# One block: the first feed-forward input products of a transformer stack in a seven-product block scheme

## Chip, cores, metric

One core of a Trainium2 chip runs the whole kernel. The metric is the device time in microseconds of one execution; the kernel before takes 3463.16 us (median of 3 runs, 3461.78 to 3463.73).

## The reference

Two blocks of two layers each are applied to 512 latent and 256 context tokens of width 1024 (768 tokens together). The change touches one stage, the input product of the feed-forward net of the first layer of the first block, where both token groups are computed:

```python
def modulate(x, g, shift, scale):
    return rmsnorm(x, g) * (1 + scale) + shift

def swiglu(h, w_in, w_out):
    g, u = jnp.split(h @ w_in, 2, axis=-1)
    return (jax.nn.silu(g) * u) @ w_out
...
        h = h + g1 * y
        h = h + g2 * swiglu(modulate(h, norm2_g[l], sh2, sc2), ffn_w_in[l], ffn_w_out[l])
        if need_ctx:
            hc = hc + cg1 * yc
            hc = hc + cg2 * swiglu(modulate(hc, norm2_g[l], csh2, csc2), ffn_w_in[l], ffn_w_out[l])
```

Everything is float32. `w_in` is 1024 x 5632 (2816 gate and 2816 up columns), `w_out` is 2816 x 1024. The shifts, scales and gates of later layers come from products with `ada_w` of a small vector.

## The kernel before

Tokens lie along the free dimension, features on the 128 partitions, in chunks of 128: the input has DC = 8 chunks, the hidden layer HC = 22. A float32 product is made in three matmuls of a reduced-precision float32 kind, so every operand is split: `high` is the operand rounded, `low` the rest, and high x high, high x low and low x high are added in PSUM. For the tokens, `x_r` holds the high and `a_r` the low parts. For the weights the ring `ringA` (four slots of 128 x 1024, one chunk's eight blocks) is filled by SyncE from `streamA`; POOL writes the high part into the ring `ringB_r`, which this stage has free, and the low part over `ringA` (`split`, two instructions of 1024 elements, lines 573 and 576).

The stage `ffn_in0` is a loop of 11 turns. Each takes two gate and two up chunks: per chunk 8 blocks x 3 parts x 2 halves of the 768 tokens = 48 matmuls of 384 columns (line 680). ScalarE applies silu to the gate, VectorE multiplies it with the up chunk in PSUM (line 2493) and writes `hidden`, which is kept whole in SBUF, in the arena. In every turn there is also one group of modulation rows: 16 short matmuls of `ada_rows` (line 789) on four tiles of `streamC`, that SyncE loads into `ringC` (2 MB a group; `load_C`, line 463), a copy on ScalarE and a fold on TensorE (line 797) for VectorE to add. Group 12 to 22 are in the turns, 23 stands behind the stage.

Each engine has its own program and runs it in order; only semaphores bind them. SyncE's queue in a turn is: two tiles of ringA, the four of ringC, two tiles of ringA. A slot's load waits for `readA`, which TensorE raises with a chunk's last matmul; a group of ringC waits for `readC`, raised by the rows of the group before. Ahead of the stage stands the norm: a spread of 1/rms over the partitions, then for each of 8 chunks a scaling on VectorE (line 2382), the shift on ScalarE that writes `x_r` (line 1779) and the low part on VectorE (line 2304); TensorE takes the chunks as they come. Behind it stands `out_product` (line 813) with `w_out`: for each hidden chunk ScalarE writes the high part (line 1853), VectorE the low part (line 2416), TensorE does 24 matmuls. x, which was spilled to DRAM, comes back in the background.

## Time and profile before

| | |
|---|---|
| median of 3 runs | 3463.16 us |
| span of the profiled execution | 3462.0 us |
| its own time | not given apart; the three runs are 3461.78, 3463.16, 3463.73 us |
| PE busy | 3294.3 us, 95% |
| DVE, ACT, POOL busy | 1884.6, 1162.7, 1087.0 us |
| mean granted TensorE clock | 0.974 of full |
| the stage, first to last matmul | 446.4 to 839.2 us |

The span is first to last instruction. PE is TensorE, PEld its weight loads, DVE VectorE, ACT ScalarE, POOL GpSimd, SPq the issues of SyncE. A busy PE is not PE at its peak, since matmuls overlap; idle time of an engine that is not the bottleneck costs nothing.

### The profile page before, as it was taken

The numbers are of one execution on the slowest core, as the hardware profiler recorded it, in microseconds if no ns is written. First come the engines' busy times: TensorE is split into PE (matmuls) and PEld (weight loads), VectorE is DVE, ScalarE is ACT, GpSimd is POOL, SyncE is SP. The second block draws the span as 40 slices with busy tenths as digits, with TensorE's granted clock in tenths as the row PEclk, the third lists the DMA queues.
The fourth block names the chain that finished last, engine by engine and source line by source line (L and its number), as shares of the span: only waits on it lengthen the run. The fifth ranks groups of instructions, "written<-read, shape, count | busy, mean of one in ns | idle before, by whom it ended". The sixth has DMA issues, their size and how long they took to land.

```text
span 3462.0 us, 54094 instructions
## 1 busy us (share of the span) xinstructions
PE 3294.3 (95%) x21348; PEld 2904.8 (84%) x21348; DVE 1884.6 (54%) x2950; ACT 1162.7 (34%) x1886; POOL 1087.0 (31%) x832
## 2 busy tenths in 40 slices
PE   6998999999998988999999999999999998899998
PEld 5876899999996666777799999999999698788876
DVE  4545520001336665022848878787887765565667
ACT  3444221111213452101243434334343232455542
POOL 3331644545553216676910000000000061212225
PEclk8999999999999998999999999999999997999999
DMA  6222232324221014445321111111111221111112
GB/s 259 89 86 110 80 126 98 139 103 148 71 86 33 29 50 146 176 165 189 105 90 48 48 54 53 53 48 44 48 40 37 98 73 56 48 44 41 48 67 79
DMA packets 83010, 294.73 MB, mean 85 GB/s; under 512 B 8208, under 2 KB 10256, under 8 KB 81936
## 3 DMA queue, kind: packets, MB, share of 16 engines
q1 hardware_dynamic: 76096, 274.30, 22.9%
q10 hardware_dynamic: 6736, 17.83, 1.3%
q8 instruction: 139, 2.28, 0.3%
q14 instruction: 39, 0.32, 0.0%
HBM read 275.32 MB, written 16.78 MB: 84 GB/s over the span
## 4 chain that ended last, share of the span: by engine, by line
PE 68%; DVE 14%; issue 5%; DVEq 4%; POOL 4%; ACT 2%; POOLq 2%; DMA 1%; SPq 0%; ACTq 0%
PE ps L680 28%; PE ps L813 13%; PE ps L1494 4%; POOL ringA_r L576 2%; PE ps L1532 2%; DVE arena L2723 2%; DVEq L2714 2%; POOLq L574 2%; DVE arena L2713 2%; DVE rstd L2729 2%; DVE arena L2719 2%; PE ps L789 2%; DVE arena L2710 1%; PE ps L1143 1%; PE ps L1594 1%
## 5 line engine op out<-in xcount | busy, mean ns | idle before, releaser
L573 POOL TENSOR_TENSOR ringB_r<-ringA,consts 128x1024 fp32r<-128x1024 f32 (+1 forms) x270 | 399.6, 1491 | 1777.1 <-DVE arena L2798 1021.7
L680 PE MATMUL ps<-x_r,ringA_r 128*128 128x384 f32 (+1 forms) x2616 | 735.7, 350 | 3.3 <-DVE rstd L2729 2.4
L680 PE MATMUL ps<-x_r,ringB_r 128*128 128x384 f32 (+1 forms) x2616 | 724.7, 346 | 11.7 <-DVE a_r L2304 9.2
L680 PEld LDWEIGHTS ps<-x_r,ringB_r 128*128 128x128 f32 x2616 | 476.2, 189 | 40.4 <-issue 20.7
L576 POOL TENSOR_TENSOR ringA_r<-ringA,ringB_r 128x1024 fp32r<-128x1024 f32 (+1 forms) x270 | 500.2, 1864 | 27.6 <-issue 0.4
L680 PEld LDWEIGHTS ps<-x_r,ringA_r 128*128 128x128 f32 x2616 | 466.5, 189 | 30.9 <-DVE rstd L2729 6.0
L680 PE MATMUL ps<-a_r,ringA_r 128*128 128x384 f32 x1472 | 374.6, 335 | 0.0
L813 PE MATMUL ps<-a_r,ringB_r 128*128 128x384 f32 (+1 forms) x1376 | 341.5, 357 | 17.7 <-DVE a_r L2416 8.0
L2493 DVE TENSOR_TENSOR arena<-arena,ps 128x768 f32 (+1 forms) x44 | 36.1, 821 | 575.5 <-PE ps L680 366.6
L680 PE MATMUL ps<-a_r,ringB_r 128*128 128x384 f32 (+1 forms) x1144 | 344.0, 355 | 0.0
L813 PEld LDWEIGHTS ps<-a_r,ringB_r 128*128 128x128 f32 x1376 | 251.6, 191 | 38.8 <-DVE a_r L2416 13.9
L680 PEld LDWEIGHTS ps<-a_r,ringA_r 128*128 128x128 f32 x1472 | 266.3, 188 | 0.0
L2416 DVE TENSOR_TENSOR a_r<-arena,a_r 128x768 fp32r<-128x768 f32 (+1 forms) x120 | 163.7, 1402 | 187.3 <-ACT a_r L1853 187.2
L680 PEld LDWEIGHTS ps<-a_r,ringB_r 128*128 128x128 f32 x1144 | 211.2, 189 | 13.1
L813 PE MATMUL ps<-a_r,ringA_r 128*128 128x384 f32 (+1 forms) x688 | 206.2, 356 | 0.0
L1853 ACT ACTIVATE a_r<-arena 128x768 fp32r<-128x768 f32 (+1 forms) x120 | 83.4, 733 | 275.7 <-PE ps L813 268.4
L624 POOL TENSOR_TENSOR x_r<-ringA,consts 128x256 fp32r<-128x256 f32 x64 | 37.2, 613 | 344.1 <-DVE arena_r L2871 286.1
L1494 PE MATMUL ps<-arena_r 128*128 128x256 f32 (+1 forms) x768 | 141.8, 310 | 2.3 <-DVE arena_r L2857 1.5
L2416 DVE TENSOR_TENSOR arena_r<-arena,arena_r 128x768 fp32r<-128x768 f32 (+1 forms) x64 | 108.3, 1730 | 51.0 <-ACT arena_r L1853 50.7
L813 PEld LDWEIGHTS ps<-a_r,ringA_r 128*128 128x128 f32 x688 | 128.1, 191 | 8.9
L1494 PEld LDWEIGHTS ps<-arena_r 128*128 128x128 f32 x768 | 119.4, 188 | 12.7 <-issue 2.3
L2723 DVE TENSOR_TENSOR arena<-arena 128x768 f32<-128x768 f32 x112 | 107.5, 960 | 30.6 <-PE ps L1293 18.4
(382 smaller groups left out, 5653.2 us busy)
## 6 DMA issues: line engine op xcount, KB each, us to landing
ringA<-streamA SPq DMA_DIRECT2D x232, 512.0 KB, 3.5
arena<-streamC SPq DMA_DIRECT2D x136, 512.0 KB, 6.8
ringB<-streamB SPq DMA_DIRECT2D x100, 512.0 KB, 3.5
x_scratch<-x ACTq DMA_DIRECT2D x8, 1024.0 KB, 7.0
x<-x_in SPq DMA_DIRECT2D x2, 3072.0 KB, 12.2
x<-x_scratch SPq DMA_DIRECT2D x3, 2048.0 KB, 10.8
a<-streamC SPq DMA_DIRECT2D x8, 512.0 KB, 12.5
x_scratch<-x ACTq DMA_DIRECT2D x2, 1536.0 KB, 7.3
```

What stands on the lines that cost most here:

```text
L573: nc.gpsimd.tensor_tensor(high_r[:, high_slot, t], ring[:, slot, t], ones[:, 0:1].broadcast_to([P, n]), ALU.mult)
L574: pool.drain()
L576: last = nc.gpsimd.tensor_tensor(ring_r[:, slot, t], ring[:, slot, t], high_r[:, high_slot, t].bitcast(F32), ALU.subtract)
L680: mm = nc.tensor.matmul(ps[:, bank + half, 0:tn], wk, src[:, k, t], start=k == 0 and i == 0, stop=k == DC - 1 and i == 2)
L789: mm = nc.tensor.matmul(ps[32 * j:32 * j + 32, b, at:at + 256], spad[:, vec, 2 * t + k, :], ring[:, t, k, r * 256:(r + 1) * 256], start=t ...
L813: mm = nc.tensor.matmul(ps[:, 2 * n + half, 0:tn], w, src[:, t], start=k == 0 and i == 0, stop=k == nk - 1 and i == 2)
L1494: mm = nc.tensor.matmul(out, w, src, start=start and i == 0, stop=stop and i == 2, skip_group_check=True)
L1532: mm = nc.tensor.matmul(ps[:, 7, :], w, src[:, k, 0:LAT], start=k == 0 and i == 0, stop=k == DC - 1 and i == 2)
L1853: nc.scalar.activation(out_ring(name, p, chunk.shape[-1])[0], chunk, ACT.Copy).then_inc(sem("out_high"), 1)
L2416: TT(low, chunk, high.bitcast(F32), ALU.subtract).then_inc(sem("out_low"), 1)
L2713: TT(halves(H["ql"][:, p, :], h), halves(B["q"], h), P_queries, ALU.mult).then_inc(sem("hg_lvl"), 1)
L2723: TT(P_queries, P_queries, both_ways(P_, h, T - 1, h, True), ALU.mult)
```

## The change

The gate chunk j and the up chunk j together are a 2 x 2 block matrix: rows gate and up, columns the two halves of the 1024 inputs (A11, A12 in the gate's tile, A21, A22 in the up's). The tokens are one too: rows the two halves of the inputs (chunks 0 to 3 and 4 to 7), columns the `left` and `right` 384 tokens. Seven products P1 to P7 of such blocks take the place of eight (Winograd's form). A product is 4 blocks x 3 parts = 12 matmuls of 384 columns into one PSUM bank. Four of them (P5, P6, P3, P7) take a sum of weight blocks and three (P5, P6, P4) a sum of token blocks. Weight sums are made by VectorE for every j, each from the one before; then ScalarE rounds, POOL subtracts: `weight_sum`, `weight_high`, `weight_low`, 512 elements each, in the five slots of ringB, which now hold the high and low part of one product's weights. A slot is free when the product five places earlier has been read. Token sums are made once, in the opening: POOL makes three (and one over a), ScalarE rounds them, VectorE makes the low parts. What the products give is put together by VectorE and ScalarE in `gates` and `ups` (C11, U4, C12, C22), with PE waiting for three of the steps per pair. P4 of pair j runs behind P1 of pair j + 1.

The token sums lie where `hidden` chunks 0 to 11 were. So these 12 are stored to DRAM, one per pair, from `gates`, and are read back in one transfer of 12 chunks when the products are done; the out product begins with the chunks 12 to 21 (`hidden_at`; w_out's rows are turned round on the host to suit). Rows of `streamC`: groups 12 and 13 are in the opening, 14 in pair 0, and 15 to 23 in the even pairs 2 to 18, before P2. None is left behind the stage.

Many semaphores of other stages are merged into shared ones, without a change of what waits for what. `FREE` grows by 256 elements a partition. The core of the diff (helpers for places and counts, the four parts of the norm and the DVE's waits are cut):

```diff
+PAIRS = HC
+STORED = 12
+PRODUCTS = [(p, j) for j in range(PAIRS) for p in (("P1", "P2", "P5", "P6", "P3", "P7") if j == 0 else
+                                                   ("P1", "P4-", "P2", "P5", "P6", "P3", "P7"))] + [("P4-", PAIRS)]
+PRODUCTS = [("P4", j - 1) if p == "P4-" else (p, j) for p, j in PRODUCTS]
+PLACE = {pj: n for n, pj in enumerate(PRODUCTS)}
+BANK = {"P1": 0, "P6": 0, "P7": 0, "P4": 0, "P2": 1, "P5": 2, "P3": 3}
+SUMS = ("P5", "P6", "P3", "P7")
+ROWS_AT = {2 * i + 2: 15 + i for i in range(9)}
...
-        FREE = 24832
+        FREE = 25088
+        hid_dram = nc.dram_tensor("hid_scratch", (P, STORED, T), F32).ap()
...
+        sums_high, sums_low = (v[:, 0:24 * HALF].rearrange("p (o c n) -> p o c n", o=2, c=4) for v in (arena_r[:], arena_r[:]))
+        sums_high, sums_low, sums = sums_high[:, 0], sums_low[:, 1], \
+            arena[:, 12 * HALF:24 * HALF].rearrange("p (c n) -> p c n", c=4)
+        left, right = slice(0, HALF), slice(HALF, T)
+        def tokens_of(p, c):
+            if p in ("P5", "P6", "P4"):
+                at = ("P5", "P6", "P4").index(p) * HALF
+                return sums_high[:, c, at:at + HALF], sums_low[:, c, at:at + HALF]
+            c, t = {"P1": (c, left), "P2": (c + 4, left), "P3": (c + 4, right), "P7": (c, right)}[p]
+            return x_r[:, c, t], a_r[:, c, t]
...
+        def weight_source(p, j):
+            gate, up = ringA[:, 2 * j % RA, :], ringA[:, (2 * j + 1) % RA, :]
+            if p in SUMS:
+                return ringB[:, place(p, j), LAT:D]
+            return {"P1": gate[:, 0:LAT], "P2": gate[:, LAT:D], "P4": up[:, LAT:D]}[p]
+        def weight_parts(p, j):
+            return ringB_r[:, place(p, j), 0:LAT], ringB_r[:, place(p, j), LAT:D]
...
+            def load_pair(j):
+                for t in range(START_A["ffn_in0"] + 2 * j, START_A["ffn_in0"] + 2 * j + 2):
+                    load_A(t // RA, t % RA)
+            def stream_pairs():
+                for j in range(PAIRS):
+                    if j == 2:
+                        load_C(13)
+                        load_C(14)
+                    load_pair(j)
+                    if j - 1 in ROWS_AT:
+                        load_C(ROWS_AT[j - 1])
+                    if 2 <= j < STORED + 2:
+                        sp.wait_ge(sem("wi_made"), made("right", j - 2))
+                        sp.dma_start(hid_dram[:, j - 2, :], gates[:, (j - 2) % 3, :]).then_inc(sem("hidden_out"), 16)
+                first = START_A["ffn_out0"] // RA
+                for s in range(RA):
+                    load_A(first, s)
+                sp.wait_ge(sem("wi_read"), len(PRODUCTS))
+                sp.wait_ge(sem("hidden_out"), 16 * STORED)
+                sp.dma_start(hidden[:, 0:STORED, :], hid_dram).then_inc(sem("hidden_out"), 16)
+                with sp.Fori(first + 1, first + COUNT["ffn_out0"][0] * COUNT["ffn_out0"][1] // RA) as g:
+                    for s in range(RA):
+                        load_A(g, s)
...
+            def weight_low(p, j):
+                n = PLACE[p, j]
+                pool.wait_ge(sem("wi_high"), n + 1)
+                if p in SUMS:
+                    pool.wait_ge(sem("wi_sum"), 4 * j + (2, 3, 3, 4)[SUMS.index(p)])
+                high, low = weight_parts(p, j)
+                nc.gpsimd.tensor_tensor(low, weight_source(p, j), high.bitcast(F32), ALU.subtract).then_inc(sem("wi_low"), 1)
+                if p == "P4":
+                    pool.drain()
+                    pool.sem_inc(readA, 2)
+            def token_sums(c):
+                sub = ALU.subtract
+                b11, b12, b21, b22 = a[:, c, left], a[:, c, right], a[:, c + 4, left], a[:, c + 4, right]
+                t1, t2, t4 = (sums[:, c, i * HALF:(i + 1) * HALF] for i in range(3))
+                pool.wait_ge(sem("a_high"), DC * SPLIT.index(1) + 2 * c + 2)
+                nc.gpsimd.tensor_tensor(t1, b12, b11, sub)
+                pool.drain()
+                nc.gpsimd.tensor_tensor(t2, b22, t1, sub)
+                nc.gpsimd.tensor_tensor(b12, b22, b12, sub)
+                pool.drain()
+                nc.gpsimd.tensor_tensor(t4, b21, t2, sub).then_inc(sem("wi_tokens"), 1)
+            def wi_products():
+                pool.wait_ge(readA, readA_after("even_out", 1, RA - 1))
+                for n, (p, j) in enumerate(PRODUCTS):
+                    weight_low(p, j)
+                    if n == 2:
+                        token_sums(0)
+                    if n == 4:
+                        for c in range(1, 4):
+                            token_sums(c)
...
+                def product(p, j, cs=range(4)):
+                    w_high, w_low = weight_parts(p, j)
+                    bank = 4 * (j % 2) + BANK[p]
+                    if cs[0] == 0:
+                        pe.wait_ge(sem("wi_low"), PLACE[p, j] + 1)
+                        if p == "P1" and j >= 2:
+                            pe.wait_ge(sem("wi_made"), made("left", j - 2))
+                        elif p == "P6":
+                            pe.wait_ge(sem("wi_made"), made("C11", j))
+                        elif p == "P7":
+                            pe.wait_ge(sem("wi_made"), made("U4", j))
+                        elif p == "P4":
+                            pe.wait_ge(sem("wi_made"), made("C22", j))
+                        elif p == "P3" and j in ROWS_AT:
+                            pe.wait_ge(sem("wi_mod"), ROWS_AT[j] - 11)
+                        elif p == "P3" and j >= 2:
+                            pe.wait_ge(sem("wi_made"), made("C12", j - 2))
+                    for c in cs:
+                        high, low = tokens_of(p, c)
+                        w = slice(c * P, (c + 1) * P)
+                        for i, (wk, src) in enumerate(((w_high, high), (w_high, low), (w_low, high))):
+                            mm = nc.tensor.matmul(ps[:, bank, 0:HALF], wk[:, w], src, start=p in ("P1", "P2", "P5", "P3") and c == 0 and i == 0,
+                                                  stop=c == 3 and i == 2, skip_group_check=True)
+                    return mm
+                def row_bank(j):
+                    return 4 * (j % 2) + 3
+                ada_rows(12, 0, 4)
+                for c in range(4):
+                    pe.wait_ge(sem("a_ready"), a_before(1) + 2 * c + 2)
+                    for p in ("P1", "P2", "P5", "P3"):
+                        mm = product(p, 0, [c])
+                        if c == 3 and p != "P3":
+                            mm.then_inc(sem("wi_read"), 1)
+                    if c == 0:
+                        ada_fold(12, 4, 256)
+                    elif c == 1:
+                        ada_rows(13, 0, 5)
+                    elif c == 2:
+                        ada_fold(13, 5, 256)
+                product("P6", 0).then_inc(sem("wi_read"), 2)
+                ada_rows(14, 0, 6)
+                product("P7", 0).then_inc(sem("wi_read"), 1)
+                ada_fold(14, 6, 256)
+                pe.wait_ge(sem("wi_mod"), 1)
+                for p, j in PRODUCTS[6:]:
+                    if (p, j) == ("P2", 1):
+                        pe.wait_ge(sem("wi_mod"), 2)
+                    elif (p, j) == ("P5", 1):
+                        pe.wait_ge(sem("wi_mod"), 3)
+                    if p == "P2" and j in ROWS_AT:
+                        pe.wait_ge(sem("wi_made"), made("C12", j - 2))
+                        ada_rows(ROWS_AT[j], 0, row_bank(j))
+                    elif p == "P6" and j in ROWS_AT:
+                        ada_fold(ROWS_AT[j], row_bank(j), 256)
+                    product(p, j).then_inc(sem("wi_read"), 1)
...
+            def weight_high(p, j):
+                n = PLACE[p, j]
+                if p in SUMS:
+                    act.wait_ge(sem("wi_sum"), 4 * j + SUMS.index(p) + 1)
+                else:
+                    for landed, value in pair_landed(j):
+                        act.wait_ge(landed, value)
+                if n >= RB:
+                    act.wait_ge(sem("wi_read"), n - RB + 1)
+                elif n < RA:
+                    act.wait_ge(readA, readA_after("even_out", 1, n))
+                nc.scalar.activation(weight_parts(p, j)[0], weight_source(p, j), ACT.Copy).then_inc(sem("wi_high"), 1)
...
+                norm_root(1)
+                for p, j in PRODUCTS[:RB]:
+                    weight_high(p, j)
+                for c in range(4):
+                    for k in (c, c + 4):
+                        act.wait_ge(sem("scaled"), DC * MODULATED.index(1) + 2 * c + k // 4 + 1)
+                        for t0, tn, v in pieces(T):
+                            t = slice(t0, t0 + tn)
+                            last = nc.scalar.activation(a[:, k, t], a[:, k, t], ACT.Identity, bias=mod[:, shift + k, v:v + 1])
+                        last.then_inc(sem("a_high"), 1)
+                    act.drain()
+                    if c == 0:
+                        for half in range(2):
+                            act.wait_ge(x_out[half], 16 * (SPILLS.index(1) + 1))
+                    nc.scalar.activation(x_r[:, c, left], a[:, c, left], ACT.Copy)
+                    nc.scalar.activation(x_r[:, c + 4, :], a[:, c + 4, :], ACT.Copy).then_inc(sem("wi_rounded"), 1)
+                    if c == 1:
+                        ada_copy(12, 4, 0, 12)
+                    if c:
+                        sums_rounded(c - 1)
+                sums_rounded(3)
+                ada_copy(13, 5, 0, 13)
...
+                for p, j in PRODUCTS[RB:]:
+                    if p == ("P3" if j else "P7"):
+                        left_copied(j)
+                    weight_high(p, j)
+                    if (p, j) == ("P7", 0):
+                        ada_copy(14, 6, 0, 14)
+                    elif p == "P7" and j in ROWS_AT:
+                        ada_copy(ROWS_AT[j], 4 * (j % 2) + 3, 0, ROWS_AT[j])
+                    if p == "P1":
+                        fifth_copied(j - 1)
+                        gate(j - 1, 0)
+                    elif p == "P5":
+                        gate(j - 1, 1)
+                fifth_copied(PAIRS - 1)
+                for half in range(2):
+                    gate(PAIRS - 1, half)
+                act.wait_ge(sem("wi_read"), len(PRODUCTS) - 1)
+                x_back(1)
...
+                in0, in1, op = {"P5": (a21, a22, ALU.add), "P6": (weight_source("P5", j), a11, ALU.subtract),
+                                "P3": (a12, weight_source("P6", j), ALU.subtract), "P7": (a11, a21, ALU.subtract)}[p]
+                if p in ("P6", "P3"):
+                    dve.drain()
+                TT(weight_source(p, j), in0, in1, op).then_inc(sem("wi_sum"), 1)
...
+                for what, c in ((scale, 0), (scale, 4), (scale, 1), (scale, 5), (low, 0), (scale, 2), (scale, 6), (sums_split, 0),
+                                (low, 1), (scale, 3), (scale, 7), (sums_split, 1), (low, 2), (sums_split, 2), (low, 3),
+                                (sums_split, 3)):
+                    what(c)
+                    if (what, c) == (sums_split, 1):
+                        rows_added(12, 4)
+                weight_sum("P7", 0)
+                rows_added(13, 5)
...
+                for j in range(PAIRS):
+                    if j:
+                        products(j - 1)
+                        weight_sum("P7", j)
+                    corner(j)
+                    if j in ROWS_AT:
+                        rows_added(ROWS_AT[j], 4 * (j % 2) + 3)
+                    partial(j)
+                    upper(j)
+                    if j == 0:
+                        rows_added(14, 6)
+                    if j + 1 < PAIRS:
+                        weight_sum("P5", j + 1)
+                    lower(j)
+                    if j + 1 < PAIRS:
+                        weight_sum("P6", j + 1)
+                        weight_sum("P3", j + 1)
+                products(PAIRS - 1)
+                dve.drain()
+                dve.sem_inc(sem("source_ready"), 1)
```

The order of SyncE's issues, before: in a turn's loop, the four tiles of ringC (`arena<-streamC`; one issue shown) behind two of ringA.

```order
L449 ISA [waits readA]
L449 DMA ringA<-streamA 128x1024
L448 REGISTER_ALU
L449 ISA [waits readA]
L449 DMA ringA<-streamA 128x1024
L462 ISA
L463 ISA [waits readC]
L463 DMA arena<-streamC 128x1024
```

SyncE after, from pair 2 on: `hid_scratch` is the DRAM store of a hidden chunk.

```order
L501 DMA ringA<-streamA 128x1024 [waits readA] x2
L575 DMA hid_scratch<-arena 128x768 [waits wi_made]
L501 DMA ringA<-streamA 128x1024 [waits readA] x2
L515 DMA arena<-streamC 128x1024 [waits readC] x4
L575 DMA hid_scratch<-arena 128x768 [waits wi_made]
L501 DMA ringA<-streamA 128x1024 [waits readA] x2
```

The second row of two tiles is pair 3, and the four of ringC behind it are group 15. Where TensorE uses that group, in pair 2, between P4 of pair 1 (`arena_r`, the token sums) and P2 of pair 2:

```order
L1088 MATMUL ps<-arena_r,ringB_r 128x384 [waits wi_made,wi_low]
L1088 MATMUL ps<-arena_r,ringB_r 128x384 x11
L913 MATMUL ps<-arena,spad 32x256 [waits landedC2,landedC1,landedC3,landedC0,wi_made]
L913 MATMUL ps<-arena,spad 32x256 x15
L1088 MATMUL ps<-x_r,ringB_r 128x384 [waits wi_low]
```

So the rows are loaded behind the pair after the one in which they are used. In the opening, ScalarE before had one shift per chunk, straight into `x_r`:

```order
L1762 ACTIVATE st<-st 128x6 [waits inv_ready]
L1779 ACTIVATE x_r<-a,mod 128x512 [waits scaled,x_out_first]
L1779 ACTIVATE x_r<-a,mod 128x256
L1779 ACTIVATE x_r<-a,mod 128x512 [waits scaled]
L1779 ACTIVATE x_r<-a,mod 128x256
```

And after, for the first two of the four chunk pairs: weights, shifts into `a`, roundings, then the rounded sums.

```order
L1991 ACTIVATE ringB_r<-ringB 128x512 [waits wi_sum]
L2011 ACTIVATE a<-a,mod 128x512 [waits scaled]
L2011 ACTIVATE a<-a,mod 128x256
L2011 ACTIVATE a<-a,mod 128x512 [waits scaled]
L2011 ACTIVATE a<-a,mod 128x256
L2017 ACTIVATE x_r<-a 128x384 [waits x_out_second,x_out_first]
L2018 ACTIVATE x_r<-a 128x768
L2011 ACTIVATE a<-a,mod 128x512 [waits scaled]
L2011 ACTIVATE a<-a,mod 128x256
L2011 ACTIVATE a<-a,mod 128x512 [waits scaled]
L2011 ACTIVATE a<-a,mod 128x256
L2017 ACTIVATE x_r<-a 128x384
```

The round parts now come behind two chunks' shifts, and the sums' behind two more.

## Rows read from the trace of the kernel before

**Rows 1.** The page, busy time of each engine and the chain by engine.

```profile
PE 3294.3 (95%) x21348; PEld 2904.8 (84%) x21348; DVE 1884.6 (54%) x2950; ACT 1162.7 (34%) x1886; POOL 1087.0 (31%) x832
...
PE 68%; DVE 14%; issue 5%; DVEq 4%; POOL 4%; ACT 2%; POOLq 2%; DMA 1%; SPq 0%; ACTq 0%
```

**Rows 2.** Groups of instructions by line and shape, 480 to 840 us: mean ns, idle before.

```profile
L680 PE MATMUL ps<-a_r,ringB_r 128*128 128x384 f32 x642 | 163.1, 334 | 0.0
...
L576 POOL TENSOR_TENSOR ringA_r<-ringA,ringB_r 128x1024 fp32r<-128x1024 f32 x41 | 98.3, 2397 | 5.8
...
L2493 DVE TENSOR_TENSOR arena<-arena,ps 128x768 f32 x21 | 20.0, 955 | 353.7 <-ACT arena L1813 192.5 <-PE ps L680 161.2
L789 PE MATMUL ps<-arena,spad 128*32 128x256 f32 x320 | 19.3, 382 | 0.0
```

**Rows 3.** Timeline of the weight loads near the stage's end: start, us, engine, line.

```profile
835.43 0.36 PEld L680 LDWEIGHTS ps<-x_r,ringA_r 128*128 128x128 f32 x2
...
838.55 0.36 PEld L680 LDWEIGHTS ps<-x_r,ringA_r 128*128 128x128 f32 x2
```

**Rows 4.** SyncE's DMA issues in the stage: start, us, line, number.

```profile
570.31 1.37 SPq L449 DMA_DIRECT2D ringA<-streamA  x2
571.99 2.09 SPq L463 DMA_DIRECT2D arena<-streamC  x4
579.67 27.86 SPq L449 DMA_DIRECT2D ringA<-streamA  x4
...
615.52 27.86 SPq L449 DMA_DIRECT2D ringA<-streamA  x4
```

**Rows 5.** The four ringC issues after 571.99 us: time to landing.

```profile
L463 SPq DMA_DIRECT2D arena<-streamC x4: 332/332/333, 572.0 to 573.7; - x4
...
DMA to landing us min/median/max: 5.5/6.6/7.6
```

**Rows 6.** Chain of waits, opening of the stage: start us, us, what.

```profile
442.71 1.15 DVE a L2382 x2
...
443.94 1.13 ACT x_r L1779 x2
...
445.10 1.16 DVE a_r L2304 x2
...
446.39 25.57 PE ps L680 x144
```

**Rows 7.** Groups by line and shape, 800 to 1500 us.

```profile
L1853 ACT ACTIVATE a_r<-arena 128x512 fp32r<-128x512 f32 x16 | 9.8, 629 | 20.4 <-PE ps L813 13.6 <-PE ps L906 6.8
```

**Rows 8.** Timelines of POOL and DVE, 851 to 862 us.

```profile
851.96 1.29 DVE L2416 TENSOR_TENSOR a_r<-arena,a_r 128x768 fp32r<-128x768 f32 x1 [4.42 <-ACT a_r L1853]
...
852.58 2.94 POOL L576 TENSOR_TENSOR ringA_r<-ringA,ringB_r 128x1024 fp32r<-128x1024 f32 x1
...
856.13 2.05 DVE L2416 TENSOR_TENSOR a_r<-arena,a_r 128x768 fp32r<-128x768 f32 x1 [2.87 <-ACT a_r L1853]
```

**Rows 9.** Chain of waits, end of the stage and hand-over: start us, us, what.

```profile
830.77 8.47 PE ps L680 x48
...
840.84 1.98 PE ps L789 x32
...
845.04 55.06 PE ps L813 x307
```

**Rows 10.** 1 us stretches: PE and PEld busy, then PEclk, DMA share, GB/s.

```profile
577.00:578.00 1.00, 1.00 (x8) 1.00 (x7) 0.00 (x0) 0.00 (x0) 1.00 (x1) 1.00 1.02 414
846.00:847.00 1.00, 1.00 (x6) 1.00 (x6) 1.00 (x2) 0.15 (x1) 0.00 (x0) 0.77 0.99 426
...
849.00:850.00 1.00, 1.00 (x5) 1.00 (x4) 0.00 (x0) 0.00 (x0) 0.00 (x0) 0.52 0.34 131
850.00:851.00 1.00, 1.00 (x7) 1.00 (x7) 0.00 (x0) 0.00 (x0) 0.46 (x1) 1.00 0.00 0
```

**Rows 11.** DMA issues, 480 to 840 us: KB each, median us to landing.

```profile
x<-x_scratch ACTq DMA_DIRECT2D x1, 3072.0 KB, 11.0
```

363 lines of the change are left out of this document (227 added, 136 removed).

## The prediction

> **What bounds the kernel now.** I read the page first: TensorE is busy for 95% of a span of 3462.0 us and the chain that ended last is 68% PE [rows 1]. The three timed runs have a median of 3463.16 us, 1.2 us above this span, so a change worked out against the trace is added to 3463.2. Then the stage that is changed, 446.4 to 839.2 us, in groups by line. One of its three kinds of matmul shows 642 instances with no idle time before them, while POOL, DVE and ACT each wait long in between; POOL's subtraction of 1024 elements takes 2397 ns, DVE's product of 768 elements 955 ns, and the modulation rows 320 short matmuls in 10 groups [rows 2]. So in this stage the end is set by the number of matmuls, and by nothing else. What one costs is its pitch, not its duration of 334 ns, for matmuls overlap: between the two rows of [rows 3] nine pairs of weight loads start, (838.55 - 835.43) / 18 = 0.1733 us. A turn of two hidden chunks starts every 615.52 - 579.67 = 35.85 us [rows 4]; 192 matmuls x 0.1733 = 33.3, so one set of modulation rows with its fold costs 2.6 us.
>
> **The sum, term by term.**
>
> *Fewer matmuls.* Before: 22 chunks x 8 blocks x 12 = 2112 matmuls of 384 columns. After: 22 x 7 x 12 = 1848, of the same width, each with its own load. 264 x 0.1733 = -45.8 us. The rows and folds are the same 12 groups; two of them fall into the opening in the new kernel, where one did and one stood in the hand-over, so I take 0 for them.
>
> *Is the inside of the stage still free of waits?* One pair of chunks is seven products of 2.08 us = 14.6 us. Per pair DVE gets four weight sums (512 elements, some 0.65 us at the rate of 955 ns for 768) and six operations of 384 (0.5 each), 5.6 us; ACT seven roundings of 512 at 629 ns [rows 7] and four operations of 384 (0.5), 6.4 us; POOL seven subtractions of 512 at half of 2397, 8.4 us. All fit in 14.6. A weight may be made as soon as the product five places earlier is read, and needs 0.65 + 0.63 + 1.2 = 2.5 us on three engines against four products, 8.3 us, of lead. The results that PE waits for (C11 before P6, U4 before P7, C22 before P4) each have one product, 2.08 us, in between, against one DVE operation of 0.5. I find no wait there; if the engines were 1.5 us later each time the cover would be gone.
>
> *The modulation rows.* This is the term that decides. PE reads group 15+i before product P2 of pair 2i+2, nine times. Before, the four tiles of a group were issued a turn ahead: issued at 571.99, needed after 600 [rows 4]. Now SyncE has them behind the two tiles of the pair after, and these wait until POOL has made the low half of P4 of pair 2i+1. Count from the end of P5 of that pair, the product that releases P4's slot: ACT copies P5 (0.5), takes the gate (0.5), rounds P4 (0.63), POOL subtracts (1.2), with four handings-over of under 0.1: 3.1 us, and SyncE issues. Then two tiles and four tiles flow. The trace has exactly this burst: two ringA issues from 570.31, four ringC issues from 571.99 [rows 4], the last one issued at 573.7 and landed at most 7.6 us later, 581.3 [rows 5]; 11.0 us from the first issue, at 414 GB/s with the engines full [rows 10]. So the rows' weights are there 14.1 us after the end of P5; PE comes for them five products later (P6, P3, P7, P1, P4), 10.4 us. PE waits 3.7 us, and since all that is queued behind on PE waits too, nothing catches up. With contention on the chain I take 3.9: 9 x 3.9 = +35 us. Bounds: 2 us each if the issues, now without the loop's register work, land 2 us sooner; 5.5 us if the chain is 1.5 us slower: +18 to +50.
> The Trainium skill's page "DMA: Bandwidth & Descriptors", section Specifications, puts what HBM gives one core at about 358 GB/s; this case's row shows 414. By the page the burst of 3.1 MB would take 8.8 us of flow for 7.6, and the term would be 9 x 5.1 = +46; the measurement decides.
>
> *The clock after such a wait.* After the hand-over, where PE stood for most of 839.2 to 845.0 [rows 9], the granted clock fell within the stretch 846 to 847, stayed at half (1.2 GHz for 2.4) in 849 to 850 and was whole again from 850 [rows 10]: some 3.5 us at half speed, 1.6 us lost. Nothing before shows a lone wait of 3.9 us in otherwise full work, so 0 to 1.6 each; I take 1.3: +12 (0 to +14).
>
> *The opening.* Before: from the spread of the norm to the first matmul four steps, 442.71 to 446.39, and then 144 matmuls in 25.57 us [rows 6], 24.95 by the pitch: work flows as if begun at 447.0, 4.3 us after the start. Now every chunk pair c needs: DVE scales two chunks (1.15 each), ACT shifts them (1.13 each) and rounds (0.5 + 0.85), POOL makes four token sums (4 x 0.9 + two drains = 3.9), ACT rounds the sums (1.25 + 0.5), DVE subtracts 384 + 768 + 1152 + 384 elements (3.4). In the orders shown above, DVE first has three weight sums (2 us); chunk 0 comes to PE at 15 us, 1 at 21.5, 2 at 26, 3 at 29.5; with its 12 matmuls PE is at 31.6 having done 48, worth 8.3. Flow as if begun at 23.3: +19. DVE's and POOL's operations with two SBUF inputs also slow each other: DVE's 768 took 1.29 and 2.05 us, POOL's 1024 2.94, where they met [rows 8], against 0.955 and 2.4. POOL and DVE meet here all the time, so I add 3: +22 (range +18 to +28). Behind it ScalarE loads a table and copies group 14 in front of the weights of pair 1: +1.5.
> The Trainium skill's page "SBUF — State Buffer", section Who interferes with whom, says that a VectorE operation with two SBUF inputs and a GpSimd one exclude each other and the loser stands still for the whole instruction. The trace agrees where they met (2.05 - 0.955 = 1.1 us lost by DVE). By it, POOL's 16 token sums and 5 subtractions (21 us) and DVE's 16 two-input operations and 3 sums (16 us) cannot overlap and the opening ends 37 us after the first of them; the term would be +26.
>
> *The hand-over.* Before, 839.24 to 845.04 with the rows of group 23 in it [rows 9], then the half clock. Now after the last product DVE makes two products of 384 (0.5 each) and the first low half (0.96), some 2.7 us, and the rows are gone from it: -3, the half clock kept. One fold less at the end of the next stage, -0.3.
>
> *The detour through DRAM.* 12 stores of 393 KB, one per pair, find the DMA engines idle for most of a turn and are not waited for. At the end 4.7 MB come back beside x's 3.1 MB (3072 KB in 11.0 us) [rows 11]: 7.9 MB at 414 GB/s = 19 us, then the fifth weight tile 1.3 us and its split on POOL 4.3 us, 25 us after the last product. PE comes for that tile after six chunks of 24 matmuls, 25 us, plus 2.7: no wait. The reloaded chunks are wanted at about 30 us. 0, at most +4.
>
> Sum: -45.8 + 35 + 12 + 22 + 1.5 - 3.3 = +21.4. 3463.2 + 21.4 = 3484.6 us.
>
> **Rivals.**
> *The rows do not wait* (the tiles land in time, because SyncE runs ahead of what I read or the burst is faster): no 35 and no 12, -25.6, 3437.6 us. For it: every other part of the inside is covered. Against: a burst of this very shape took 11.0 us, and would have to take 7. This is the case on the other side.
> *They wait half as long and the clock holds:* -45.8 + 18 + 22 + 1.5 - 3.3 = -7.6, 3455.6 us.
> *Slower still:* DVE, POOL and ACT hinder each other all through, the chain to P4 takes 1.6 us more (9 x 1.6 = 14) and the opening +26: +39, 3503 us. For it: [rows 8]. Against: POOL has a full 6 us free per pair.
> *The reload is late:* the fifth tile lands behind both big loads and is missed by 4 us and a fallen clock: +6 on the forecast, 3490 us. For it: the lead and the need differ by 3 us only.
>
> **How the numbers follow.** The forecast 0.53, rows not waiting 0.16, half as long 0.12, slower still 0.13, late reload 0.06. A measurement here tells a change from none at about 0.2%, 7 us. Faster by more: 0.16 + half of 0.12 = 0.22. Slower by more: 0.53 + 0.13 + 0.06, less 0.03 of the forecast's lower tail, 0.69; the rest, 0.09, is no change. The forecast's own range is 3468 (waits of 2.4 us, no clock falls) to 3498. The range to hold the time 8 times in 10 reaches from 3446, which takes in the half-waits, to 3503.
>
> **What the profile of after would show.** Matmuls of the stage 1848 at 0.173 us; PE's waits led by the modulation rows waiting for streamC, nine of some 4 us, each followed by a stretch at half clock; the first product's matmuls 13 to 16 us after the spread, with gaps up to 32; from there to the end of the stage some 380 us; a hand-over under 3 us. If the rows' wait is missing or under 2 us, or PE waits for POOL's low halves inside the pairs, the forecast is wrong.

## The result, and the profile after

The changed kernel is slower, as forecast. Its median over 4 runs is 3494.1 us (3490.4 to 3497.0), against 3462.5 us (3460.3 to 3463.7) for the kernel before in the same series. The ratio is 1.0094, with a 95% interval of 1.0081 to 1.0107: +31.6 us. The forecast was 3484.6. The profiled execution took 3490.4 us with a span of 3488.1, that is 26.1 above the span before. The traces account for these 26 us; the median lies 5.5 us further.

The page of the changed kernel, its TensorE row and its chain by engine:

```profile
PE 3262.4 (94%) x21084; PEld 2867.9 (82%) x21084; DVE 2043.3 (59%) x3148; ACT 1261.7 (36%) x2101; POOL 1119.2 (32%) x914
...
PE 63%; DVE 15%; issue 5%; POOL 4%; DVEq 4%; DMA 3%; ACT 3%; POOLq 2%; SPq 1%; ACTq 0%
```

TensorE has the 264 instructions fewer that the block scheme saves. It is busy for 31.9 us less, and yet the span is longer. In the chain PE falls from 68% [rows 1] to 63% and DMA rises from 1% to 3%: somewhere a transfer is now what ends last. TensorE's waits from 430 to 900 us name it (columns: who waited, for whom, us in total, times, longest):

```profile
PE ps L913 <- DMA arena<-streamC: 32.5, 9, 4.1
PE ps L1088 <- DVE a_r L2804: 18.1, 4, 15.1
PE ps L937 <- DVE a_r L2678: 4.8, 1, 4.8
...
PE ps L1088 <- DVE arena L2832: 2.1, 1, 2.1
...
PE ps L1088 <- DVE arena L2844: 0.7, 1, 0.7
```

The first row is the modulation rows, nine times; the second the opening; the third the hand-over to the output stage; the fourth, of 2.1 us, stands at product P7 of the first pair. Nothing inside the other pairs waits for a sum, a rounding or GpSimd, apart from 0.7 us at the last pair.

The chain of waits through one of the nine (start us, us, what):

```profile
494.37 0.56 DVE arena L2851
...
495.01 0.98 DVE arena L2853
495.99 1.71 DVE ringB L2763
497.73 0.64 ACT ringB_r L1991
...
498.44 2.55 POOL ringB_r L735 x2
500.98 1.33 POOLq L737
502.33 0.33 SPq L501
...
503.17 0.43 SPq L515
...
504.67 8.30 DMA arena<-streamC
512.97 0.14 issue
513.10 3.22 PE ps L913 x32
```

Read it upward from the last row. TensorE's 32 short matmuls start when the fourth tile of the rows' group has landed, 8.3 us after its issue. SyncE issued it in a row behind the two tiles of the next pair (L501), and it could issue none of the six before 502.33, when GpSimd had made the low half of P4 and so freed the slot. (The row `POOLq L737` covers that third subtraction: GpSimd makes three in a row, from 498.44 to 502.24.) That in turn stands behind VectorE's work for the pair before. One thing the prediction had not seen is here too: one of VectorE's operations in this chain is over 1 us, or nearly 1 us, longer than I had put it, while GpSimd works beside it. At this wait it is the weight sum L2763, 1.71 us for 0.65; at the other eight it is the result before it, L2853, 1.47 us for 0.5, and the weight sum takes 0.69.

The granted clock around this wait (columns: stretch, us, busy PE and the others, then PEclk, DMA share, GB/s):

```profile
509.00:513.00 4.00, 0.01 (x1) 0.00 (x0) 2.73 (x3) 0.63 (x1) 2.25 (x3) 1.00 0.88 357
513.00:514.00 1.00, 0.90 (x16) 0.65 (x20) 0.00 (x0) 0.00 (x0) 0.89 (x1) 0.79 0.12 46
514.00:516.00 2.00, 2.00 (x24) 0.94 (x16) 0.00 (x0) 0.00 (x0) 0.00 (x0) 0.50 0.03 8
516.00:520.00 4.00, 4.00 (x24) 3.75 (x21) 0.56 (x1) 1.02 (x2) 0.24 (x1) 0.88 0.00 0
```

TensorE stands still from 509 to 513, and falls to 1.2 GHz just after it has begun again. At seven of the nine waits the 5 or 6 us behind them show this, with a mean clock of 0.50 to 0.72; at two (those that end at 624.5 and 696.2 us) they show 1.00. The length of the wait doesn't tell them apart: these two were 3.2 and 3.3 us long, and after two others of 3.2 and 3.3 us the clock fell.

The account of the 26 us, from landmarks of the two traces:

| stretch | before | after | difference |
|---|---|---|---|
| last spread of the norm to last product | 442.6 to 839.2 | 442.9 to 867.6 | +28.1 |
| last product to first output matmul | 5.8 | 4.8 | -1.0 |
| first output matmul starts | 845.0 | 872.3 | +27.3 |
| from there to the end | 2617.0 | 2615.8 | -1.2 |

The changed kernel also comes to the spread 0.3 us later. Inside the first line: from the first product of the second pair, 489.92, to 867.57 are 377.65 us. Of these 1776 matmuls at 0.1733 take 307.8, nine groups of rows at 2.57 take 23.1 and the nine waits 32.5. That leaves 14.3: 0.7 of wait and 13.6, nearly all of it the half clock. The fewer matmuls being worth -45.8, the opening is left with 28.1 + 45.8 - 32.5 - 14.3 = 27.1. This is a remainder: what the clock takes in the opening is in it.

### The profile page after: what moved, and what is told of

Read it like the earlier page. It is cut to its first block, busy times and chain, and to the rows that moved or that the text cites. A ratio compares the mean times of both kernels' runs of the same rounds, so it can differ in the third digit from the quotient of the medians.

```text
span 3488.1 us, 53894 instructions
## 1 busy us (share of the span) xinstructions
PE 3262.4 (94%) x21084; PEld 2867.9 (82%) x21084; DVE 2043.3 (59%) x3148; ACT 1261.7 (36%) x2101; POOL 1119.2 (32%) x914
## 4 chain that ended last, share of the span: by engine, by line
PE 63%; DVE 15%; issue 5%; POOL 4%; DVEq 4%; DMA 3%; ACT 3%; POOLq 2%; SPq 1%; ACTq 0%
PE ps L804 18%; PE ps L937 13%; PE ps L1088 6%; PE ps L1673 4%; DMA arena<-streamC 3%; PE ps L1711 2%; DVE arena L3109 2%; POOL ringA_r L659 2%; DVEq L3100 2%; POOLq L657 2%; PE ps L913 2%; DVE arena L3099 2%; DVE rstd L3115 2%; DVE arena L3105 1%; DVE arena L3096 1%
## 5 line engine op out<-in xcount | busy, mean ns | idle before, releaser
L804 PE MATMUL ps<-x_r,ringA_r 128*128 128x384 f32 (+1 forms) x1912 | 556.3, 356 | 3.4 <-DVE rstd L3115 2.5
L804 PE MATMUL ps<-x_r,ringB_r 128*128 128x384 f32 (+1 forms) x1912 | 543.0, 349 | 10.4 <-DVE a_r L2566 8.1
L804 PEld LDWEIGHTS ps<-x_r,ringA_r 128*128 128x128 f32 x1912 | 339.0, 189 | 30.8 <-DVE rstd L3115 6.0
L937 PE MATMUL ps<-a_r,ringB_r 128*128 128x384 f32 (+1 forms) x1376 | 341.5, 357 | 20.0 <-DVE a_r L2678 11.5
L937 PEld LDWEIGHTS ps<-a_r,ringB_r 128*128 128x128 f32 x1376 | 251.8, 191 | 41.0 <-DVE a_r L2678 17.8
L804 PEld LDWEIGHTS ps<-a_r,ringA_r 128*128 128x128 f32 x1472 | 266.0, 188 | 0.0
L1088 PE MATMUL ps<-x_r,ringB_r 128*128 128x384 f32 x704 | 194.6, 345 | 20.1 <-DVE a_r L2804 18.1
L804 PE MATMUL ps<-a_r,ringB_r 128*128 128x512 f32 (+1 forms) x440 | 165.1, 387 | 0.0
L1088 PE MATMUL ps<-arena_r,ringB_r 128*128 128x384 f32 x792 | 148.6, 338 | 0.7 <-DVE arena L2844 0.7
L1088 PEld LDWEIGHTS ps<-arena_r,ringB_r 128*128 128x128 f32 x792 | 138.2, 188 | 1.3 <-issue 1.0
## 6 DMA issues: line engine op xcount, KB each, us to landing
arena<-hid_scratch SPq DMA_DIRECT2D x1, 4608.0 KB, 19.4
```

The source lines that it names most:

```text
L804: mm = nc.tensor.matmul(ps[:, bank + half, 0:tn], wk, src[:, k, t], start=k == 0 and i == 0, stop=k == DC - 1 and i == 2)
L937: mm = nc.tensor.matmul(ps[:, 2 * n + half, 0:tn], w, src[:, t], start=k == 0 and i == 0, stop=k == nk - 1 and i == 2)
L1088: mm = nc.tensor.matmul(ps[:, bank, 0:HALF], wk[:, w], src, start=p in ("P1", "P2", "P5", "P3") and c == 0 and i == 0, stop=c == 3 and i = ...
```

## The experiments

All were run beside the kernel before, which lay at 3460.7, 3462.3 and 3462.7 us in the three series. Times are medians of unprofiled and profiled runs together.

**The rows' group fetched one pair earlier.** The first theory to test was that the nine waits and the clock behind them are the whole loss inside the pairs.

```
                     load_pair(j)
-                    if j - 1 in ROWS_AT:
-                        load_C(ROWS_AT[j - 1])
+                    if j in ROWS_AT:
+                        load_C(ROWS_AT[j])
```

> The group of modulation rows of pair j is fetched right after the weight tiles of pair j instead of one pair later. My theory: TensorE's nine waits for these rows (32.5 us together in the changed kernel's trace) and the half clock after seven of them (about 14 us) are the whole loss inside the pairs, so this kernel is 40 to 48 us faster than the changed one: 3446 to 3454 us, ratio to before 0.9955 to 0.9975. The nine waits are gone from the list of waits and the stage from the first product of pair 1 to the last one takes about 331 us (1776 matmuls at 0.1733 and nine groups of rows of 2.57 us) instead of 377.7. Rival A: the rows were only the last of several things to be late, and the sums or TensorE's banks are late next: less than half of it comes back, 3470 us or more, and other waits stand in their place. Rival B: the clock falls for other reasons than these waits: only the 32.5 us come back, about 3462 us, and the windows of half clock stay.

Measured: 3445.0 us (3441.6 to 3446.3), ratio to before 0.9954 (0.9937 to 0.9970). That is 49.1 us under the changed kernel, 1 us more than I had allowed for, and 15.7 under the kernel before. Its TensorE waits, all of the window from 430 to 900 us:

```profile
PE ps L1088 <- DVE a_r L2804: 18.0, 4, 15.1
PE ps L937 <- DVE a_r L2678: 4.8, 1, 4.8
PE ps L831 <- DVE rstd L2745: 2.4, 1, 2.4
PE ps L1088 <- DVE arena L2832: 2.1, 1, 2.1
PE ps L847 <- ACT st L1936: 0.8, 1, 0.8
PE ps L1088 <- DVE arena L2844: 0.7, 1, 0.7
```

and the engines and the clock over all its pairs but the first (columns as above):

```profile
490.00:822.00 332.00, 331.26 (x2100) 320.32 (x2100) 159.75 (x221) 131.07 (x242) 192.58 (x150) 1.00 0.40 143
```

The row with streamC is gone and no other took its place, so the rival that something else is late next has fallen. There TensorE is busy for 331.3 of 332 us at a clock of 1.00: the rival that the clock falls for another reason has fallen too. From the first product of pair 1 to the first output matmul this kernel takes 337.3 us (490.01 to 827.32), the changed one 382.4 (489.92 to 872.34). The difference of 45.1 is 32.5 us of waits and 12.6 of clock. So the block scheme had a net gain of 16 to 19 us in it, and the place of one fetch turned it into a loss.

**The rows' group ahead of the pair's tiles.** The same pair of fetches, exchanged.

```
+                    if j - 1 in ROWS_AT:
+                        load_C(ROWS_AT[j - 1])
                     load_pair(j)
-                    if j - 1 in ROWS_AT:
-                        load_C(ROWS_AT[j - 1])
```

> Only the order of two fetches is exchanged against the changed kernel: the group of rows of pair j-1's place is issued ahead of the weight tiles of pair j, one pair later than in the kernel with early rows... that is, still within the pair that needs it. Queue theory (the group lands late since it stands behind the two weight tiles of 1.5 MB in one queue, 8.3 us issue to landing): the nine waits shrink by some 3 us to about 1 us each, 5 to 12 us together instead of 32.5. If the clock falls after any wait, seven or more windows of half clock stay and the time is about 3470 us; if a wait of 1 us is too short for that, they go as well and it is about 3455 us. Rival: the landing is set by the issue (the wait for the tile of the ring that is freed last) and not by what stands ahead in the queue: waits stay over 3 us each, time within 5 us of the changed kernel's 3494.

> The kernel with the rows' group ahead of the weight tiles once more, beside the three built on it: 3438 to 3446 us, the ratio to before between 0.9935 and 0.9965. It is the base against which they are read. If it lies under 3442 again, fetching ahead of the tiles is a little better than fetching a pair early (3445.0 before), otherwise they are the same.

Measured: 3440.8 us (3440.1 to 3445.9), ratio 0.9948 (0.9932 to 0.9965), and in the second series 3446.5 (3441.6 to 3450.3), 0.9959 (0.9945 to 0.9972). The two lie on both sides of the kernel with early rows, so the two remedies are not told apart; the second set is 0.5 us above what I had written for it. But both theories of this run were wrong: of nine waits that I expected at 1 us, none is left. SyncE's issues show why (start us, us, engine and line). First the changed kernel:

```profile
502.33 0.80 SPq L501 DMA_DIRECT2D ringA<-streamA  x2
503.17 1.93 SPq L515 DMA_DIRECT2D arena<-streamC  x4
```

and with the rows ahead of the tiles:

```profile
494.52 1.97 SPq L515 DMA_DIRECT2D arena<-streamC  x4
500.45 0.80 SPq L501 DMA_DIRECT2D ringA<-streamA  x2
```

The rows are now issued 5.9 us ahead of the tiles, and not side by side with them. The exchange moved them past two things: the 1 MB of tiles in the DMA queue (2 x 512 KB; the 1.5 MB in my expectation was wrong), and the wait in which SyncE stands for a free slot. I had counted only the first.

**The rows behind the wait, ahead of the tiles.** So the two were taken apart.

```
+                    if j - 1 in ROWS_AT:
+                        t = START_A["ffn_in0"] + 2 * j
+                        sp.wait_ge(readA, t + 1)
+                        load_C(ROWS_AT[j - 1])
                     load_pair(j)
-                    if j - 1 in ROWS_AT:
-                        load_C(ROWS_AT[j - 1])
```

> SyncE first waits for GpSimd to free the slot of the weight tile (the wait that stood ahead of both fetches in the changed kernel), then issues the rows' group and only then the pair's two tiles. So the wait stays ahead of the rows, and only the two tiles of 1 MB are taken out from ahead of them in the queue. From the traces: issue at 502.3, as the tiles' in the changed kernel; 2 MB at the 410 GB/s that the long transfer showed and some 2 us of latency end at 509.4 to 510, while TensorE comes to them at 509.0. Theory of the wait: nine waits of 0.5 to 1.5 us are left (5 to 12 us together), so that about a quarter of the delay was SyncE's wait and three quarters the two tiles. Rival, the tiles are all: no wait is left, as with the fetch ahead of the wait. Rival, SyncE's wait is all: waits of over 3 us. If the clock falls after such short waits too, each costs 1.3 to 2.1 us besides and the time is 3455 to 3465; if it doesn't, 3448 to 3455 us.

Measured: 3455.1 us over 12 runs (3450.0 to 3463.4), ratio 0.9981 (0.9972 to 0.9991). Its waits at the rows, whose matmuls have line 915 in this kernel:

```profile
PE ps L915 <- DMA arena<-streamC: 8.6, 8, 1.4
...
PE ps L915 <- DVE arena L2853: 0.6, 1, 0.6
```

and stretches round the first of them, and over all pairs but the first:

```profile
508.00:509.00 1.00, 0.83 (x16) 0.66 (x20) 1.00 (x2) 0.00 (x0) 0.58 (x1) 1.00 1.02 418
509.00:511.00 2.00, 2.00 (x28) 1.45 (x18) 0.60 (x1) 0.91 (x2) 0.66 (x1) 1.00 0.75 297
...
490.00:822.00 332.00, 322.79 (x2048) 312.99 (x2048) 155.27 (x215) 127.23 (x236) 185.41 (x145) 1.00 0.38 138
```

Eight waits of 1.1 us are left of nine of 3.6, and one of 0.6 for VectorE. So taking the two tiles from in front of the rows took 2.5 us off each wait, and taking SyncE's own wait away as well took off the 1.1 that remain. Both theories that name one cause alone have fallen, and the share written down beforehand, a quarter for SyncE's wait, is about what came out (1.1 of 3.6). It is not the size of the delay: the first of these groups is issued 12.6 us after the first product of pair 1 behind SyncE's wait and 6.9 us without it, so the wait held it back by 5.7 us, and all but 1.1 of that was lead that nobody needed. That wait alone was not taken away. In the profiled execution the clock held at 1.00 through all of these short waits. But the median is at the upper edge of what I had written for a clock that holds, and the spread over the 12 runs is 13 us. The mean granted clock of each run is known: 0.976 in the profiled one, which was the shortest, and 0.970 to 0.974 in the other eleven. In those the clock was low for longer; where, can't be seen, so the profiled execution doesn't stand for them.

**Token sums left out on GpSimd.** The opening cost more than forecast, and I held the contention of VectorE and GpSimd to be the reason.

```
-                nc.gpsimd.tensor_tensor(t1, b12, b11, sub)
+                n = slice(0, 8)
+                nc.gpsimd.tensor_tensor(t1[:, n], b12[:, n], b11[:, n], sub)
                 ...
```

> The kernel with early rows, in which GpSimd's four sums of token blocks at each chunk work on 8 of 384 columns, so that this computation is left out nearly whole; VectorE's own part and all waits are as they were. Contention theory: in the opening VectorE's sums take 1.2 to 1.75 us because GpSimd works beside them, and the opening is GpSimd's and VectorE's; it is then 6 to 12 us shorter than in the kernel with early rows, and the first product starts 3 to 6 us sooner. Rival: the opening is set by the spread of the chunks and the order of the products, and the opening stays within 2 us.

Measured: 3436.9 us (3435.5 to 3443.2), ratio 0.9938 (0.9922 to 0.9955), 8.1 under the kernel with early rows. The groups by line and shape from 442 to 490 us (count, busy us, mean ns), first of the changed kernel:

```profile
L2803 DVE TENSOR_TENSOR arena_r<-arena,arena_r 128x1152 fp32r<-128x1152 f32 x4 | 7.0, 1750 | 0.0
L2798 DVE TENSOR_TENSOR a_r<-a,x_r 128x768 fp32r<-128x768 f32 x4 | 6.5, 1626 | 0.0
...
L2797 DVE TENSOR_TENSOR a_r<-a,x_r 128x384 fp32r<-128x384 f32 x4 | 4.8, 1190 | 3.5 <-POOL arena L751 3.5
L2804 DVE TENSOR_TENSOR a_r<-a,x_r 128x384 fp32r<-128x384 f32 x4 | 3.8, 960 | 0.0
...
L749 POOL TENSOR_TENSOR a<-a 128x384 f32<-128x384 f32 x4 | 5.4, 1356 | 0.0
```

and without GpSimd's sums (the lines are one further down):

```profile
L2804 DVE TENSOR_TENSOR arena_r<-arena,arena_r 128x1152 fp32r<-128x1152 f32 x4 | 5.4, 1352 | 1.0 <-ACT x_r L2002 1.0
L2799 DVE TENSOR_TENSOR a_r<-a,x_r 128x768 fp32r<-128x768 f32 x4 | 4.9, 1216 | 0.0
...
L2798 DVE TENSOR_TENSOR a_r<-a,x_r 128x384 fp32r<-128x384 f32 x4 | 3.0, 749 | 0.5 <-ACT x_r L2019 0.5
...
L2805 DVE TENSOR_TENSOR a_r<-a,x_r 128x384 fp32r<-128x384 f32 x4 | 2.2, 550 | 0.0
```

The same four operations take 3.87 us a chunk instead of 5.53, and VectorE no longer waits 3.5 us for GpSimd. From the start of the first rows to the first product of pair 1 it is now 37.0 us (443.52 to 480.51) instead of 47.1 in the kernel with early rows: 10.1 less, as expected. Not all of it is the opening's work. Up to product P7 of the first pair it is 34.5 us instead of 43.0, 8.6 less: 4 x 1.66 = 6.6 of this is VectorE's operations becoming faster, the rest time in which it had waited for GpSimd, whose results come sooner too. So this run bounds contention and GpSimd's own work together. The other 1.5 us is the clock: from P7, ahead of which TensorE waits 2.1 us in both kernels, to the first product of pair 1 are 2.5 us at a granted clock of 1.00 here, and 4.1 us at 0.58 in the kernel with early rows.

**The opening's products started earlier.** Three of the four first products need no token sum, yet they waited for it.

```
-                    pe.wait_ge(sem("a_ready"), a_before(1) + 2 * c + 2)
-                    for p in ("P1", "P2", "P5", "P3"):
+                    for p in ("P1", "P2", "P3", "P5"):
+                        if p in ("P1", "P5"):
+                            pe.wait_ge(sem("a_ready"), a_before(1) + 2 * c + (2 if p == "P5" else 1))
```

> The kernel with the rows' group ahead of the tiles, in which the opening's three products that need no token sum (P1, P2, P3) start after the first of VectorE's two steps of a chunk, and only P5 waits for the second. The first product starts 2.7 us sooner (the two operations of the second step, 1.75 and 0.96 us), and after the last sums only one group of three matmuls stands before P6 instead of four (1.56 us less). VectorE theory: the opening ends 1 to 2 us sooner, no more, since VectorE's last sum sets it. Rival, TensorE's own work sets it: all 2.7 us and the waits of 2 us behind it come back, 4 us.

Measured: 3441.9 us (3440.1 to 3444.1), ratio 0.9945 (0.9932 to 0.9959); the kernel it was built on had 3446.5 in the same series and 3440.8 in the other. In the traces the first product starts 12.8 us after the first rows instead of 18.3, but product P7 of the first pair comes only 0.9 us sooner (42.2 us after them instead of 43.0): 5.5 us of head start, 0.9 kept, since VectorE's last sum ends the opening in either order. The theory of VectorE as the bound stands (I had said 1 to 2); the time itself is inside the scatter of its base. The first output matmul comes 2.3 us sooner, but the other 1.4 is the clock, not the order: behind the same wait of 2.1 us it was granted at 1.00 in this trace and at 0.58 in its base's, and with this very opening once more, in the last kernel of the next section, at 0.65.

**The hand-over in another order.** VectorE rounds the first chunk of the output stage before it makes the last pair's last result, and frees two of the four banks for it.

```
-                dve.sem_inc(sem("product_free"), 1 if name == "even_out" else 4)
+                dve.sem_inc(sem("product_free"), {"even_out": 1, "ffn_out0": 2}.get(name, 4))
 ...
-                for p in range(4 if name == "even_out" else 0, 2 * nk):
+                for p in range({"even_out": 4, "ffn_out0": 1}.get(name, 0), 2 * nk):
 ...
+                dve.drain()
+                dve.sem_inc(sem("product_free"), 2)
+                out_low("ffn_out0", 0, lambda k: hidden[:, hidden_at(k), :])
```

> The kernel with the rows' group ahead of the tiles, in which VectorE rounds the first chunk of the output stage ahead of the last pair's last sum. My theory: the wait of 4.8 us before the first output matmul shrinks to 2.5 to 3.3 us, since the sum of 1.5 us and the first contended rounding no longer stand in a row: 1.5 to 2.3 us less. Rival: GpSimd's splitting of the last result (2.2 and 2.9 us) is what ends last, and the wait stays over 4.3 us.

> The kernel with the rows' group ahead of the wait and the tiles and the hand-over in the other order, once more: 3435 to 3443 us, ratio to before 0.992 to 0.9945, and 3 to 6 us under the kernel with the fetch order alone (3440.8 and 3446.5 in its two sets). If it lies above 3443, the gain of the hand-over is not told from the scatter.

Measured: 3438.0 us (3435.2 to 3442.4), ratio 0.9932 (0.9918 to 0.9945), 8.5 under its base in the same series; again, 3440.9 (3434.0 to 3446.4), 0.9941 (0.9927 to 0.9956), which is 5.6 under one set of its base and level with the other. By the times alone the gain is not surely told from the scatter; the traces show it. From the first rows to the first output matmul are 379.8 us instead of 384.5, 4.7 less. The hand-over of the changed kernel, on VectorE and then on TensorE:

```profile
867.61 0.56 DVE L2851 TENSOR_TENSOR arena<-arena,ps 128x384 f32<-128x384 f32 x1 [2.52 <-PE ps L1088]
868.25 1.47 DVE L2853 TENSOR_TENSOR arena<-arena 128x384 f32<-128x384 f32 x1
869.95 11.89 DVE L2678 TENSOR_TENSOR a_r<-arena,a_r 128x768 fp32r<-128x768 f32 x5 [0.23 <-issue]
...
872.34 1.65 PE L937 MATMUL ps<-a_r,ringB_r 128*128 128x384 f32 x4 [4.77 <-DVE a_r L2678]
```

and in the other order:

```profile
820.59 1.82 DVE L2678 TENSOR_TENSOR a_r<-arena,a_r 128x768 fp32r<-128x768 f32 x1 [0.69 <-ACT a_r L2112]
822.40 0.56 DVE L2851 TENSOR_TENSOR arena<-arena,ps 128x384 f32<-128x384 f32 x1
...
822.46 0.96 PE L937 MATMUL ps<-a_r,ringB_r 128*128 128x384 f32 x4
...
825.27 0.97 PE L937 MATMUL ps<-a_r,ringB_r 128*128 128x384 f32 x4 [0.46 <-DVEq L2683]
```

A rounding of 1.82 us that stood behind the last product now lies beside it. The 4.8 us become 0.1 and a later 0.5, where I had expected 2.5 to 3.3 to be left: I had still put one of the last pair's sums in front of the output stage's first chunk, which needs neither. And behind the gap the first four matmuls take 0.96 us instead of 1.65, for the clock does not fall. The rival has fallen: GpSimd's splits run on as before and nobody waits for them. Both edits together:

> Rows' group ahead of the weight tiles, the opening that starts products before the token sums are split, and the hand-over with the first output chunk rounded ahead of the last pair's last result, together. My theory: the sum of the two single edits, 2.5 to 4 us less than with the fetch order alone: 3437 to 3440 us, ratio to before about 0.994. Rival: VectorE is the bound at both places, so that a different order only moves its waits: within 1 us of the kernel with the fetch order alone.

3440.3 us (3438.1 to 3442.2), ratio 0.9938 (0.9925 to 0.9952). The sum that I expected doesn't show: it is not under the hand-over alone. In its trace the first output matmul comes at 821.4, 1.0 us earlier than with the hand-over alone, so at most that was to be had. The medians of the kernels with one of the two better fetch orders, and of those built on them with all their work, lie between 3438 and 3447, and one kernel run twice moved by 5.6 us. Which of them is best stays open. That each is faster than the kernel before does not.

**The stores to DRAM, twice.**

```
                         sp.dma_start(hid_dram[:, j - 2, :], gates[:, (j - 2) % 3, :]).then_inc(sem("hidden_out"), 16)
+                        sp.dma_start(hid_dram2[:, j - 2, :], gates[:, (j - 2) % 3, :]).then_inc(sem("hidden_out"), 16)
```

> The kernel with early rows, in which each of the 12 result chunks that go to DRAM is stored twice (a second copy in a tensor that nobody reads), both being waited for before the tile is used again. My theory: the detour is hidden and costs nothing, so doubling its stores (4.7 MB more) moves the time by less than 2 us against the kernel with early rows. Rival: the stores compete with the weight tiles or hold ScalarE's copy of a later pair, some 0.2 to 0.5 us a pair: 3 to 6 us more.

Measured: 3446.1 us (3440.0 to 3449.3), 1.1 above the kernel with early rows, inside the scatter, which is too wide to rule out the rival's 3 us. The traces do: from the first product of pair 1 to the first output matmul, where all the stores lie, are 337.3 us in both kernels. The stores cost nothing there. The reload was not doubled. For it there is only the trace: 4608 KB, 19.4 us to landing, and from 866 to 960 us of the changed kernel TensorE has no wait but that of the hand-over.

## Why the prediction was right, and where its terms were off

| term | forecast | measured in the trace |
|---|---|---|
| fewer matmuls | -45.8 | -45.8 by count and pitch |
| rows' waits | 9 x 3.9 = +35 | +32.5, nine times, mean 3.6 |
| clock after them | +12 | +13.6 (12.6 against early rows), and 0.7 at the last pair |
| opening | +22 and +1.5 | +27.1, as a remainder |
| hand-over, a fold | -3.3 | -1.0; with the rest of the span -2.2 |
| stores and reload | 0 | 0 |
| sum | +21.4 | +25.9; the spans differ by 26.1 |

*Inside of the stage free of waits:* right. With early rows TensorE is busy for 331.3 of 332 us. Some of VectorE's and GpSimd's operations were longer than I took them (most weight sums 0.68 or 0.69 us for my 0.65, but one of the four in a pair 1.18 and single ones up to 1.78; GpSimd's subtraction 1.28 for 1.2), and the cover of four products held all the same.

*The rows' waits:* right in place, number, cause and size, but not in the whole path. GpSimd freed the slot 4.0 us after the end of P5 (498.3 to 502.3), not 3.1, and the burst landed 10.6 us after that, not 11.0; 14.6 in all for 14.1. I had counted from P5 through ScalarE to a GpSimd that was free. ScalarE did finish rounding P4's weights 1.9 us after P5 (500.19), near my 1.6. But GpSimd came to them only 0.8 us later: it was in a row of subtractions that had begun late, because VectorE's weight sum for P7 was late. So the chain that ended last starts at P4 of the pair before and runs through VectorE and GpSimd's row, at all nine waits. The path that I had counted, from P5, lies close beside it, and that the number came out near is partly luck. The case on the other side, that the rows don't wait, did not happen, though the two fetch orders show that it was one line away: made deliberately, it gives 3445.0 us. I had priced it at 3437.6; of the 7 us between, 3.6 are the opening and some 2 the hand-over below.

*The clock:* right. Here a wait of 3.2 to 4.1 us was followed by half speed seven times in nine; I had taken 1.3 of a possible 1.6 each.

*The opening:* the term that was too small, by 3.6 us. I priced the contention of VectorE and GpSimd at a flat 3 us. By the run without GpSimd's sums VectorE's operations alone lose 6.6, and with what it waits for GpSimd 8.6. I also had no term for the clock behind the 2.1 us wait at P7, which took 1.5 us in the changed kernel's trace. The rule that I had set against my number, that of the Trainium skill's page "SBUF — State Buffer", section Who interferes with whom, made the term +26 and with the 1.5 us behind it 27.5; measured were 27.1. Part of that closeness is luck, since 1.5 of the 27.1 is the clock. Its picture, that one engine stands still while the other works, fits single operations better than their means. Of VectorE's eight subtractions of 384 elements three took 0.55 us and five 1.30 to 1.53, about one GpSimd sum of 1.00 us more. GpSimd stood still at times too: seven of its 16 sums took 1.00 to 1.02 us and the others 1.15 to 1.95, where I had taken 0.9 for all.

*The hand-over:* 2 us too small. I took 0.5 us for each of the last two results and 0.96 for the first rounding. The row of the changed kernel has 1.47 for the second result, and the first rounding ends 2.4 us after its start, both beside GpSimd's splits. It is the same error as in the opening: durations read where an engine was alone, used where it is not.

*What the trace doesn't hold:* the medians lie 5.5 us further apart than the two profiled spans. The profiled execution of the changed kernel was its shortest. Executions of one kernel differ here by 4 to 13 us, those of the kernel before too (11.3 over 17 runs of the last series). The changed kernel has about ten places more where the clock may fall or not, which could make the difference. The mean granted clocks speak for it: its two longest runs, 3495.9 and 3497.0 us, have 0.966 and 0.967, the two shorter ones 0.970 and 0.969. In which places it fell is not shown.

## What to carry to other kernels

When a saving makes a stage shorter, look at every fetch whose lead was a turn of that stage, and at what stands ahead of it on the issuing engine: a wait for something else delays all that is queued behind it as surely as bytes do. The block scheme here was worth 46 us and cost 27 to start; the other 45, waits and clock, came off with one fetch moved ahead of another. And price operations at the duration that they have beside the partner they will meet, not at the one they have alone.

## What the runs showed of the hardware that was not expected

- Eight lone waits of 1.1 us in otherwise full TensorE work left the granted clock at 1.00 in the execution profiled, though the eleven others of that kernel had a lower mean clock; waits of 3.2 to 4.1 us were followed by 1.2 GHz seven times in nine. An edit that only shortens a wait may so win more than the wait: nine waits shortened from 32.5 us together to 9.2 brought the median down by 39, from 3494.1 to 3455.1.
- One and the same wait may cost more or less. Ahead of P7 of the first pair every variant waits 2.1 us. The 16 matmuls behind it took 4.1 us at a mean granted clock of 0.58 in six traces, those of the changed kernel and of the one with early rows among them, and 2.5 us at 1.00 in three; two lay between. A difference of 1.5 us between two traces can be this and nothing else.
- A VectorE subtraction of 384 elements from two SBUF tiles took 550 ns in one place, 749 in another, and 960 and 1190 in the same two places beside GpSimd's sums. These are means; single ones took 0.55 us or 1.30 and more. GpSimd's operations on 8 columns instead of 384 took 0.2 us in two of the four places, for 1.4 and 1.5.
- Beside 4.7 MB more of stores, waited for by nobody on the path, the stretch that holds them took 337.3 us as without them.
